# Hybrid retention and forgetting-attention step on 8 cores: the root moved into the key weights' table, and retention queries made turned in plain fp32

### Which function is being tuned?

```python
def rmsnorm(x, g):
    return x * lax.rsqrt(jnp.mean(x * x, axis=-1, keepdims=True) + EPS) * g

xn = rmsnorm(h, norm1_g)                       # rows of 1024
z = jnp.einsum('btd,de->bte', xn, w_in)
rq, rk, rv, rg, fq, fk, fv, ff, ga, gb = jnp.split(z, cuts, axis=-1)
rq = rotary(rq.reshape(b, t, 4, 128), pos)     # x1*cos - x2*sin, x2*cos + x1*sin
rk = rotary(rk.reshape(b, t, 4, 128), pos) * 128 ** -0.5
# retention_block
scores = jnp.einsum('bhnd,bhmd->bhnm', qf, kf) * decay
inner = jnp.einsum('bhnm,bhmv->bhnv', scores, vf)
cross = jnp.einsum('bhnd,bhdv->bhnv', qf * jnp.exp(lg * (n + 1.0))[..., None], state)
new_state = exp(lg * c_len) * state + einsum('bhmd,bhmv->bhdv', kf * decay_to_end, vf)
```

### What does the change do?

1. The squared root is multiplied into the small table of key weights (`kprior`), once it is known; the second x is split by a plain copy and a subtraction. So its splits don't wait for the root, but the high and low splits of the weighted keys (`key_weights`, `key_rows_low`) now do. Two tiles of the second x are loaded amid the first rows.
2. The loads of rows start when the last of `x_first` has landed, not when the first piece of `x_rest` has. The squares are interleaved with the splits of x, not with the key weights.
3. The retention queries are made by 32 plain fp32 products, query channels on partitions, from the core's own rows `x_mine`, which are made early instead of after the cumulative sums; the strip is not split. They are rotated by a product with a half-swap permutation and by tables of cosines and signed sines; the two transposes of queries are gone.
4. The residual copy of x (`hT`) is loaded late, on GpSimd's queue. In the forgetting keys' loop ScalarE copies the turned block out ahead of its square root.

```diff
     def pieces(u):
 
+        if U_RQ <= u < U_RV:
+            return []
         return [row_of_unit(x) for x in range(4)] if u < U_RQ else [slice(0, unit_cols(u))]
...
-            sp.dma_start(hT[:], x_mine_T).then_inc(const_in, 16)
+            for dst, src in ((q_turns[:], c_turns), (q_swap[:], c_swap)):
+                sp.dma_start(dst, src).then_inc(qt_in, 16)
...
+            def load_again(i):
+                half, b = divmod(i, NB - 1)
+                m = again_rows(b)
+                c0 = block_cols(b)[0]
+                pool.dma_start(xs[i % AGAIN][0:m, :], x_tok[c0:c0 + m, 512 * half:512 * half + 512]).then_inc(xs_in[i % AGAIN], 16)
+
+            pool.wait_ge(x1_in[KC - 1], 16)
             for b in range(NB):
                 if b >= 4:
                     pool.wait_ge(x_sq, b - 3)
                 m = block_rows(b)
                 c0, c1 = block_cols(b)
                 pool.dma_start(xr[b % 4][0:m, :], x_tok[c0:c1, :]).then_inc(x_in[b % 4], 16)
-
-            pool.wait_ge(x_sq, NB)
-            for i in range(2 * (NB - 1)):
-                half, b = divmod(i, NB - 1)
-                m = again_rows(b)
-                c0 = block_cols(b)[0]
-                c1 = c0 + m
+                if b == 5:
+                    load_again(0)
+                    load_again(1)
+
+            for i in range(2, 2 * (NB - 1)):
+                if i in (2, 4):
+                    pool.wait_ge(x_sq, 6 if i == 2 else NB)
                 if i >= AGAIN:
                     pool.wait_ge(kx_used, i - AGAIN + 1)
-                pool.dma_start(xs[i % AGAIN][0:m, :], x_tok[c0:c1, 512 * half:512 * half + 512]).then_inc(xs_in[i % AGAIN], 16)
+                load_again(i)
...
+            pool.dma_start(hT[:], x_mine_T).then_inc(h_in, 16)
...
+            def query_heads(x):
+
+                if x == 0:
+                    pe.wait_ge(xm_ok, 1)
+                    for u in (U_RQ, U_RQ + 1):
+                        pe.wait_ge(w_landed[slot_of(u)], 16)
+                dense_free(N_RQ + x)
+                for e in range(2):
+                    h = 2 * x + e
+                    for k in range(KC):
+                        mm = nc.tensor.matmul(dense(N_RQ + x)[:, e * MINE:e * MINE + MINE],
+                                              w_raw[slot_of(U_RQ + k // 4)][:].rearrange("p (k m) -> p k m", k=4)[:, k % 4, h * P:h * P + P],
+                                              xm[:, k, :], start=k == 0, stop=k == KC - 1)
+                mm.then_inc(dense_done, 1)
+
+            def query_swapped(x):
+                pe.wait_ge(rqraw_ok, x + 1)
+                if x == 0:
+                    pe.wait_ge(qt_in, 32)
+                turn_free(G_SWAP + x)
+                for e in range(2):
+                    mm = nc.tensor.matmul(turn(G_SWAP + x)[:, e * MINE:e * MINE + MINE], q_swap[:], qraw[:, 2 * x + e, :], start=True, stop=True)
+                mm.then_inc(turn_done, 1)
...
+                    if i == NB:
+                        query_swapped(0)
+                        query_swapped(1)
...
-            for x, b in enumerate((B_FEW, B_OWN)):
-                strip_block(N_RQ + x, U_RQ, b, 512)
+            for x in range(2):
+                query_heads(x)
...
-            for x, rows in enumerate((rows_k[0], rows_k[1], rows_q[0], rows_q[1])):
+            for x, rows in enumerate((rows_k[0], rows_k[1])):
...
-            for c in range(len(X_CHUNKS)):
-                x_high(c)
-            act.wait_ge(pool_ok, 2)
-            act.wait_ge(prior_in, 32)
-            for b in range(NB):
-                x_square(b)
-                if 1 <= b < OTHERS:
-                    key_weights(b - 1)
-            root(rtx, P, NB)
-            key_weights(OTHERS - 1)
-            act.wait_ge(r_ok, 1)
...
-                ins = nc.scalar.activation(xs_hi[0:m, i % AGAIN, :], xs[i % AGAIN][0:m, :], ACT.Copy, scale=x_again_root(i, m))
+                ins = nc.scalar.copy(xs_hi[0:m, i % AGAIN, :], xs[i % AGAIN][0:m, :])
                 if m == NM:
-                    ins = nc.scalar.activation(xs_hi[stacked(2), i % AGAIN, :], xs[i % AGAIN][0:NM, :], ACT.Copy, scale=x_again_root(i, m))
+                    ins = nc.scalar.copy(xs_hi[stacked(2), i % AGAIN, :], xs[i % AGAIN][0:NM, :])
...
+            x_high(0)
+            act.wait_ge(pool_ok, 2)
+            x_square(0)
+            x_square(1)
+            x_high(1)
+            x_square(2)
+            x_square(3)
+            x_high(2)
+            x_square(4)
+            x_square(5)
+            x_high(3)
+            x_square(6)
+            x_square(7)
+            x_again_high(0)
+            x_square(8)
+            root(rtx, P, NB)
+            x_again_high(1)
+            act.wait_ge(kp_ok, 1)
+            for b in range(OTHERS):
+                key_weights(b)
+                if b + 2 < OTHERS:
+                    x_again_high(b + 2)
+                if b == 4:
+                    wait_turn(act, G_ROOT)
+                    nc.scalar.copy(root_mine[:], turn(G_ROOT)[:, 0:MINE]).then_inc(turn_read[G_ROOT % 2], 1)
             key_weights(B_FEW)
-            for b in range(3, AGAIN):
-                x_again_high(b)
-            wait_turn(act, G_ROOT)
-            nc.scalar.copy(root_mine[:], turn(G_ROOT)[:, 0:MINE]).then_inc(turn_read[G_ROOT % 2], 1)
-            for b in range(AGAIN, NB - 1):
-                x_again_high(b)
-            split_to(U_RQ + 1)
+            x_again_high(B_FEW)
             kx_high(0)
-            for b in range(NB - 1):
+            x_again_high(NB - 1)
+            x_again_high(NB)
+            for x in range(2):
+                n = N_RQ + x
+                wait_dense(act, n)
+                nc.scalar.copy(qraw[:, 2 * x:2 * x + 2, :].rearrange("p h t -> p (h t)"), dense(n)[:, 0:2 * MINE]).then_inc(rqraw_ok, 1)
...
-                root(rt, m, 4)
                 if i:
                     fox_turned(i - 1)
+                root(rt, m, 4)
...
+                nc.vector.tensor_tensor(kprior[:, 0:OTHERS, :], kprior[:, 0:OTHERS, :], square.unsqueeze(2).to_broadcast([P, OTHERS, RH]), ALU.mult)
+                nc.vector.tensor_scalar(kprior[0:NM, B_FEW, :], kprior[0:NM, B_FEW, :], x_root(B_FEW, NM), None, ALU.mult).then_inc(kp_ok, 1)
...
-                nc.vector.scalar_tensor_tensor(xs_lo[i % AGAIN][0:m, :], xs[i % AGAIN][0:m, :], x_again_root(i, m), xs_hi[0:m, i % AGAIN, :],
-                                               ALU.mult, ALU.subtract).then_inc(xs_lo_ok, 1)
+                nc.vector.tensor_tensor(xs_lo[i % AGAIN][0:m, :], xs[i % AGAIN][0:m, :], xs_hi[0:m, i % AGAIN, :],
+                                        ALU.subtract).then_inc(xs_lo_ok, 1)
...
             x_low(0)
-            x_low(1)
             dve.wait_ge(rot_in, 32)
             key_rows(0)
+            key_rows(1)
+            x_low(1)
+            key_rows(2)
+            key_rows(3)
             x_low(2)
-            key_rows(1)
+            key_rows(4)
             x_low(3)
-            for b in range(2, 6):
-                key_rows(b)
+            key_rows(5)
+            key_rows(6)
+            x_again_low(0)
             dve.wait_ge(prior_in, 32)
-            key_rows_low(0)
-            key_rows_low(1)
-            key_rows(6)
-            key_rows_low(2)
-            key_rows_low(3)
             x_roots()
-            for b in range(3):
-                x_again_low(b)
-            key_rows_low(4)
+            for b in range(5):
+                key_rows_low(b)
+                x_again_low(b + 1)
             key_rows(B_FEW)
             key_rows_low(5)
+            x_again_low(6)
+            key_rows_low(6)
+            wait_turn_read(dve, G_ROOT)
+            nc.vector.tensor_tensor(xm[:, :, 0:OWN_S], xf[:, :, FIRST_MINE:FEW], xf[:, :, FEW_LO + FIRST_MINE:FEW_LO + FEW], ALU.add)
+            link(nc.vector.tensor_tensor(xm[:, :, OWN_S:], xw_hi[:], xw_lo[:], ALU.add))
+            nc.vector.tensor_tensor(xm[:], xm[:], root_mine[:].unsqueeze(1).to_broadcast([P, KC, MINE]), ALU.mult).then_inc(xm_ok, 1)
+            key_rows_low(B_FEW)
+            x_again_low(B_FEW)
             key_rows(B_OWN)
-            for b in range(3, NB - 1):
-                x_again_low(b)
-                if b < 5:
-                    key_rows_low(b + 3)
-            split_to(U_RQ + 1)
...
+            dve.wait_ge(qt_in, 32)
+            dve.wait_ge(rot_ok, NB)
+            cosT, sinT = (q_turns[:, x, :].unsqueeze(1).to_broadcast([P, 2, MINE]) for x in range(2))
+            sines = rotB[:, 0:2 * MINE].rearrange("p (h t) -> p h t", h=2)
             for x in range(2):
-                rotate(N_RQ + x, B_FEW + x, few_q, rows_q[x][:])
+                g = G_SWAP + x
+                dst = rqT[:, 2 * x:2 * x + 2, :]
+                dve.wait_ge(rqraw_ok, x + 1)
+                nc.vector.tensor_tensor(dst, qraw[:, 2 * x:2 * x + 2, :], cosT, ALU.mult).then_inc(dense_read[(N_RQ + x) % 2], 1)
+                wait_turn(dve, g)
+                if x:
```

(87 more changed lines are left out.)

10 lines of the change are left out of this document (2 added, 8 removed).

### Where does the old version spend its time?

How to read it: one execution, slowest core, us unless ns; L and a number is a source line. 1 busy time by engine, 2 the same in 40 slices (tenths; PEclk the granted TensorE clock), 3 DMA queues, 4 the chain that set the end, 5 groups by cost and what they waited for, 6 DMA issues and landing times.

```text
span 635.8 us, 10267 instructions; the slowest of 8 cores (630.3 to 635.8 us)
## 1 busy us (share of the span) xinstructions
PE 624.6 (98%) x4212; PEld 569.6 (90%) x4212; DVE 271.1 (43%) x679; ACT 192.8 (30%) x520; POOL 57.2 (9%) x106
## 2 busy tenths in 40 slices
PE   9997899999999999999999999999999999999998
PEld 8886688888668888899999999999899999999998
DVE  4696976644556444532234026665201333331000
ACT  5685633332422342310311434444220011110000
POOL 0112111000001211100000202222000000000000
PEclk9998899999999999999999999999999999999999
DMA  8975425433103311310107865999998999999300
GB/s 238 279 232 164 143 67 185 166 133 133 34 20 110 139 55 50 102 67 23 67 1 268 245 224 168 282 285 272 319 336 312 333 349 335 345 347 328 132 19 18
DMA packets 26207, 116.44 MB, mean 183 GB/s; under 512 B 4872, under 2 KB 6440, under 8 KB 17072
## 3 DMA queue, kind: packets, MB, share of 16 engines
q1 hardware_dynamic: 17184, 86.04, 39.9%
q0 software_dynamic: 8832, 29.73, 15.9%
q10 hardware_dynamic: 144, 0.00, 0.0%
HBM read 108.28 MB, written 7.48 MB: 182 GB/s over the span
## 4 chain that ended last, share of the span: by engine, by line
PE 86%; DMA 5%; ACT 4%; DVE 2%; SPq 2%; issue 1%; POOL 0%; ACTq 0%; DVEq 0%
PE banks L979 24%; PE banks L766 14%; PE banks L768 13%; PE banks L767 13%; PE banks L1143 9%; PE banks L1040 3%; DMA x_rest_T<-x_rest 2%; PE banks L794 2%; PE banks L795 2%; DMA x_rows<-x_tok 2%; ACT x_squares L1181 1%; PE banks L1028 1%; ACT k_weighted_rows_hi L1192 1%; PE banks L923 1%; DMA x_rows_again<-x_tok 1%; SPq L598 1%
## 5 line engine op out<-in xcount | busy, mean ns | idle before, releaser
L766 PE MATMUL banks<-w_hi,x_first_lo 128*128 128x344 f32 (+1 forms) x176 | 63.2, 359 | 0.0
L768 PE MATMUL banks<-w_hi,x_first_hi 128*128 128x344 f32 (+1 forms) x176 | 62.5, 355 | 0.0
L767 PE MATMUL banks<-w_lo,x_first_hi 128*128 128x344 f32 (+1 forms) x176 | 62.1, 353 | 0.0
L766 PE MATMUL banks<-w_hi,x_rest_lo 128*128 128x512 f32 (+1 forms) x144 | 52.5, 364 | 0.0
L768 PE MATMUL banks<-w_hi,x_rest_hi 128*128 128x512 f32 (+1 forms) x144 | 51.6, 358 | 0.0
L767 PE MATMUL banks<-w_lo,x_rest_hi 128*128 128x512 f32 (+1 forms) x144 | 51.3, 356 | 0.0
L568 DVE TENSOR_TENSOR w_lo<-w_raw,w_hi 128x2048 fp32r<-128x2048 f32 (+2 forms) x24 | 37.2, 1580 | 25.4 <-ACT w_hi L563 25.4
L766 PEld LDWEIGHTS banks<-w_hi,x_first_lo 128*128 128x128 f32 x176 | 33.0, 188 | 3.9 <-issue 0.7
L768 PEld LDWEIGHTS banks<-w_hi,x_first_hi 128*128 128x128 f32 x176 | 33.1, 188 | 3.6
L1289 ACT ACTIVATE row_squares<-banks 128x128 f32<-128x128 f32 x64 | 16.8, 277 | 63.9 <-PE banks L768 63.9
L767 PEld LDWEIGHTS banks<-w_lo,x_first_hi 128*128 128x128 f32 x176 | 33.1, 188 | 3.4
(11 more groups left out here) (335 smaller groups left out, 1272.3 us busy)
## 6 DMA issues: line engine op xcount, KB each, us to landing
w_raw<-w_own SPq DMA_DIRECT2D x21, 1024.0 KB, 17.0
w_plain<-w_own SPq DMA_DIRECT2D x21, 1024.0 KB, 15.4
w_extra<-w_own SPq DMA_DIRECT2D x18, 1024.0 KB, 15.3
w_raw<-w_strips SPq DMA_DIRECT2D x10, 1024.0 KB, 7.8
fkT_head<-fox_keys_T POOLq DMA_DIRECT2D x8, 536.0 KB, 6.3
neg_cumsum_bc<-neg_cumsum POOLq DMA_DIRECT2D x8, 536.0 KB, 7.8
w_raw<-w_fv SPq DMA_DIRECT2D x6, 688.0 KB, 5.4
x_rows<-x_tok POOLq DMA_DIRECT2D x8, 512.0 KB, 8.4
```

The lines of the kernel that those rows point to most:

```text
L766: nc.tensor.matmul(out, a_lo, b_hi, start=first, stop=False)
L767: nc.tensor.matmul(out, a_hi, b_lo, start=False, stop=False)
L768: return nc.tensor.matmul(out, a_hi, b_hi, start=False, stop=last)
```

### How fast was the old version?

| what | before |
|---|---|
| median of 3 runs | 641.87 us |
| the profiled execution's own time | 637.6 us |
| its span, slowest core (core 0) | 635.8 us |
| spans and granted clock of all cores | 630.3 to 635.8 us, 0.995 to 1.000 |
| busy PE, DVE, ACT, POOL | 624.6, 271.1, 192.8, 57.2 us |
| chain that ended last | PE 86%, DMA 5%, ACT 4% |
| chain by line, fp32 products of own rows (L979) | 24% |
| 22 to 40 us: matmuls of TensorE | 79 in 18.00 us busy |
| 150 to 200 us, 200 to 300 us: PE busy | 49.09 and 100.00 us |
| ACT: last of the nine squares of rows starts, takes | 51.70, 1.06 us |
| PE waits up to 200 us | x_rows_again_lo 5.6 us, ones 1.0 us, fkT_stage 0.9 us, rkT 0.3 us |
| 0 to 75 us: DMA | 16.54 MB, mean 221 GB/s |

### Faster or slower?

New time over old: 0.9876, so faster.

The changed kernel took 633.86 us, the median of 4 runs, against 641.47 us before, now of 4 runs too: ratio 0.9876, 95% interval 0.9839 to 0.9914, 8.0 us of 641.47. Set against the kernel before a second time, on another chip, it had 0.9907 (0.9880 to 0.9933), 6.0 us of 641.6. It is faster by 0.9 to 1.2%.

The account below looks back on a forecast made before the run. TensorE was taken to bound the kernel, 624.6 of 635.8 us. Terms 6 + 1.3 + 1.4 + 0.4 = 9.1 us, less 1 because the slowest core paid most for the clock, gave 633.5 us, between 629.5 and 639.5.

Parts of the forecast that it names:

- what was won before 180 us reached the end: On TensorE: behind 200 us it hardly waits, so what is won early should reach the end.
- the start of the second reading: TensorE's waits of 3.51 and 2.10 us for x_rows_again's low split, plus low clock: 6 of 9.1 us won.
- the low clock behind them: After TensorE's two waits, granted clock of 0.92, 0.92 and 0.87 over 10, 12 and 13 us, costing 3.5 us.
- a root that comes a few microseconds sooner: Ahead of the key weights: root a few microseconds earlier, because the squares no longer alternate with them.
- The new queries: Queries' strip on TensorE: 9.1 us of matmuls become 32 plain fp32 products and 4 swaps, 7.8 us; wins 1.3.
- the saved splits of the queries' weights: In the queries' stage: the splits saved lie beside TensorE; no gain counted.
- The transposes: The two transposes of queries go, with the wait inside them (0.30 and 0.66 us): about 1.4 us won.
- The turned block: Forgetting keys' loop: the earlier copy of the turned block may win 0.4 us.
- The way to a slower end: Early rows' loads delay x_rest and the root still comes late: two waits of some 5 us, low clock, about 646 us.
- The feared delay of x_rest: Rows' early loads might delay x_rest's first piece, which lands at 24.4 us and feeds TensorE at 28.9.

### Why was the prediction right on the time, and where its sum was wrong?

**The time.** 633.5 us was forecast, 633.86 measured. Direction, size and limit held: TensorE bounds the kernel, and what was won before 180 us reached the end but for under a microsecond (6.7 us by then, 6.0 at the end, in the mean of the cores). The sum behind the number did not hold, and that it came out so close was in part luck.

**The main cause.** The gain is TensorE's time between about 57 and 180 us, and two fifths to a half of it by the traces, most of it by the times, come from the order of work on ScalarE and VectorE. With only three moves of order in the kernel before (ScalarE weights the few key rows later, VectorE rotates the core's own key rows later, and ScalarE copies the turned block ahead of its square root), and neither the root's move nor the early tiles nor the new queries, the ratio was 0.9922 (5.0 us of 641.6), and the changed kernel on the same chip had 0.9907 (6.0 us). By the traces the moves are worth less: TensorE came to the fifth block of the forgetting keys at 175.1 us with the moves alone, at 177.9 in the kernel before and at 171.3 and 172.7 in two profiles of the changed one, which is 2.8 us against 5.2 to 6.7. Two stages hold the order's part: the first half of the K^T x product fell from 23.07 to 21.04 us in the mean of the cores with the moves alone (20.38 and 21.11 changed), and the first blocks of the forgetting keys from 34.16 to 32.66. The surest part of the rest is TensorE's shorter program, 2.0 - 1.0 + 1.3 = 2.3 us.

**The step that failed: the start of the second reading.** The prediction wanted 6 of 9.1 us from TensorE's two waits for the second x and the low clock behind them, by way of two tiles loaded early and a root that comes a few microseconds sooner. The first wait, ahead of the second reading, stayed: the stage that holds it took 27.86 us before and 27.47 in one profile of the changed kernel, 28.60 in another. The root did not come sooner to speak of: VectorE's steps for it began at 53.6 us before in the mean of the cores, and at 53.2 and 53.9 in the two profiles. The first of the nine squares of rows started 3.4 to 3.7 us sooner, but the last at 51.1 and 51.9 us, against 50.8 before, because the squares no longer alternate with the key weights but with the splits of x, and wait longer for rows (6.1 us on core 0, 1.8 before). Behind the root the key weights' high and low splits still have to come, so the wait only moved from one split to another. The early tiles brought nothing: without them the kernel was no slower (0.9862 against 0.9876), and the last square started at 47.8 us in the mean, against 49.5 to 51.9 in four profiles with them. They share a DMA queue with the rows that the root waits for, and the first one's split stands ahead of the last square on ScalarE (0.5 us).

**What came in its place.** The second wait, in the middle of the first half, was 1.1 to 3.0 us on seven of eight cores, and it was gone on all. It was not the late root. ScalarE had stood 5.60 us for the few key rows of the last block, whose weights TensorE takes last, and weighted them until 69.9 us, ahead of a tile of x (tile 3) that TensorE wanted at 69.5. VectorE rotated the core's own key rows until 69.9 us, ahead of the same tile. Moving both behind the tiles in the kernel before, with the root and the loads as they were, removed the wait on all six cores that could be read. The Trainium skill, page "PSUM — Partial Sum Buffer", section "Engine vs sequencer instructions", says that ScalarE's and VectorE's queues are strictly first in, first out. The trace agrees: tile 3's split starts at 69.96 us, directly behind the last weight of the few rows.

**The new queries.** Forecast 1.3 us, measured 1.0: 2.0 in their stage less 1.0 for the swaps. The 32 products took (88.11 - 80.99) / 32 = 0.222 us each, against the 0.217 read from the chain, and the four swaps 1.0 us, not 0.9. The Trainium skill, page "FP8 and Floating Point Precision", section "TensorE Precision Notes", gives true fp32 four passes. An estimate from it, taking one of the 132 columns per cycle, is 4 x 132 / 2.4 GHz = 0.220 us, and the trace agrees. The prediction also held that the saved splits of the queries' weights lie beside TensorE; in the new order they would not: with the old queries put back in the changed kernel five of eight cores waited 1.2 to 2.0 us for the two weight units' low splits, and the ratio was 0.9956.

**The transposes.** Forecast 1.4 us, measured 2.12 - 0.79 = 1.33.

**The turned block.** Forecast 0.4 us for ScalarE's earlier copy in the forgetting keys' loop, measured 1.5: with the old order put back alone, that stage went from 32.66 to 34.16 us. Each of three waits shows as 0.3 us and costs 0.5. The term had been sized below what even the view showed, 0.9 us.

**The way to a slower end.** The feared delay of x_rest did not come: its low part was ready at 30.0 us on a core where TensorE took it at 31.05. In the second profile of the changed kernel one core waited 1.2 us for the low split of another piece, the core's own rows of x.

The low clock is no part that the change removed for good: three cores of the kernel before lost 1.8 to 3.2 us to it in the first half, none in one profile of the changed kernel, and three again 1.5 to 2.7 us in another. The prediction's 3.5 us of it for the slowest core was nearly right: 3.2 by the length of its first half (25.65 less the wait of 2.10, against 20.38).

So the right total came, in the mean of the cores, from one term too large by about 3 us (6 against 2.7 + 0.4) and others too small or left out. On the slowest core of each profile the two stages of the second reading did shorten by 6.2 us, 5.3 of them in the first half, because that core of the kernel before had paid 25.65 us for the first half where the mean was 23.07. That is about the 6 forecast, but it came neither by way of the early tiles nor by an earlier root.

What stays open: how the 6 to 8 us divide between order and the rest closer than this. The parts found by undoing one at a time are 1.8 to 3.8 us for the second reading, 3.1 to 5.1 for the queries and 0 to 2.0 for the turned block; they overlap, and the two comparisons of the same kernel differ by 2 us. Whether the earlier rows' loads give anything alone is not settled: with the loads put back the kernel was 1.7 to 3.7 us slower by its times, but the root came no later. What each of the two moves gives alone to the second wait's end is open too.

### What carries over to other kernels?

When an engine waits for a low split, look at what the producers did just before it in their own order: here a few small operations for the last block of a loop stood ahead of the tile wanted next, and moving such work gained about as much as the rework around it. A prefetch on a queue that also carries what the critical chain needs can be a delay of that chain; ask which transfer is wanted first, and take the prefetch out once to see. And size a wait by the stage's length between fixed points on all cores, not by the idle time that the view of waits gives.

### What did the runs show of the hardware that was not expected?

A wait of TensorE did not always bring low clock. After a wait of 2.97 us (one core of the changed kernel) the first half took 20.38 us, with a granted clock of 1.00; after one of 3.17 us (in another profile of it) it took 21.92, and after 2.17 us, with the turned block's old order put back, 21.91, both with a granted clock of 0.92 over the half. So 1.5 us hung on it. The 2.97 and the 2.17 us were on the same core, and the shorter wait is the one that brought the low clock: neither the length of such a wait nor the core tells it alone.
